# Scan decays from a row in DRAM: cumulative sums broadcast by DMA and masked by GpSimd, in place of products on TensorE

## What was changed

PE now makes the cumulative sums of chunks 1 and 2 a second time, head-major: two products at `cum`, with the 16 columns of dA as weights and the triangle as moving data, into 16 partitions x 128 each. ACT copies them to CUMT (in STD), SP writes CUMT to a scratch in DRAM (16 KB), and for each chunk reads it back in four transfers, each of which broadcasts 2 KB (4 heads x 128) to all 128 partitions of MT. GpSimd adds the mask (f32, `K_MASKT`) in place, four heads at a time (`masked`). ACT takes the exponential in place in MT. `decay_pairs`, its marks, its PSUM banks, `id_b` and `maskT_b` (two of four casts of DVE in each layer of the first block) are gone. The values are the same but for the order of sums.

```diff
+        CUMT = STD[0:16, 0:T].rearrange("p (n t) -> p n t", n=2)
+        cum_rows_out = sem("cumulative_rows_out")
+        cum_rows = nc.dram_tensor("cumulative_rows", (2, 16 * P), F32, kind="Internal").ap()
+        cum_rows_in = [sem(f"cumulative_rows_in{gq}") for gq in range(4)]
-        CASTS = ((id_b, K_ID), (tri_b, K_TRI), (one_b, K_ONE), (maskT_b, K_MASKT))
+        CASTS = ((tri_b, K_TRI), (one_b, K_ONE))
...
+            def cumulative_rows(n):
+                if n == 2:
+                    sp.wait_ge(QM.sem, QM.at("y1"))
+                sp.wait_ge(cum_rows_out, 16)
+                for gq in range(4):
+                    row = cum_rows[n - 1:n, gq * 512:gq * 512 + 512]
+                    sp.dma_start(MT[:, 4 * gq:4 * gq + 4, :].rearrange("p h t -> p (h t)"), row.to_broadcast([P, 512])).then_inc(cum_rows_in[gq], 16)
             for i, start in enumerate(starts):
                 c = XU + i
+                if c == SU + 7:
+                    sp.wait_ge(BM.sem, BM.at("decays"))
+                    with nc.allow_non_contiguous_dma(reason="rows of cumulative sums"):
+                        sp.dma_start(cum_rows.rearrange("n (h t) -> h n t", h=16), CUMT).then_inc(cum_rows_out, 16)
+                elif c == SU + 8:
+                    cumulative_rows(1)
...
             for u in range(8):
+                if u == 1:
+                    cumulative_rows(2)
...
-            def decay_pairs(n, gq):
-                for r in range(4):
-                    dst = psum[:, L_B[n][gq], r * P:(r + 1) * P]
-                    pe.matmul(dst, id_b[:, :], maskT_b[:, :], start=(r == 0), stop=False, skip_group_check=True)
-                    h = n * 16 + gq * 4 + r
-                    mm = pe.matmul(dst, DTX[:, 2, h:h + 1].to_broadcast([P, P]), K[:, K_TRI], start=False, stop=True,
-                                   skip_group_check=True)
-                mm.then_inc(QM.sem, QM.inc(f"l{n}{gq}"))
...
+                    for n in range(2):
+                        mm = pe.matmul(psum[0:16, 7, P + n * P:P + n * P + P], DTX[:, 2, 16 + n * 16:32 + n * 16], K[:, K_TRI],
+                                       start=True, stop=True, skip_group_check=True)
                     mm.then_inc(QM.sem, QM.inc("cum"))
...
-                elif h == 9:
+                elif h == 13:
                     pe.wait_ge(BM.sem, BM.at("tok1"))
-                    for gq in range(3):
-                        decay_pairs(1, gq)
-                elif h == 10:
-                    pe.wait_ge(BM.sem, BM.at("lt10"))
-                    decay_pairs(1, 3)
-                elif h == 13:
                     pe.wait_ge(EM.sem, EM.at("mt13"))
...
                     features(1)
-                    decay_pairs(2, 0)
-                elif h == 21:
+                elif h == 23:
                     pe.wait_ge(EM.sem, EM.at("uly1"))
-                    decay_pairs(2, 1)
-                    decay_pairs(2, 2)
-                    pe.wait_ge(BM.sem, BM.at("lt20"))
-                    decay_pairs(2, 3)
-                elif h == 23:
                     pe.wait_ge(EM.sem, EM.at("mt23"))
...
             def decay_exp(n, gq):
-                act.wait_ge(QM.sem, QM.at(f"l{n}{gq}"))
+                act.wait_ge(HM.sem, HM.at(f"lm{n}{gq}"))
...
-                    ins = act.activation(MT[:, h, :], psum[:, L_B[n][gq], r * P:(r + 1) * P], ACT.Exp,
+                    ins = act.activation(MT[:, h, :], MT[:, h, :], ACT.Exp,
...
                     act.wait_ge(EM.sem, EM.at("cums"))
+                    act.activation(CUMT, psum[0:16, 7, P:3 * P].rearrange("p (n t) -> p n t", n=2), ACT.Copy)
...
+            def masked(n):
+                for gq in range(4):
+                    pool.wait_ge(cum_rows_in[gq], 16 * n)
+                    m = MT[:, 4 * gq:4 * gq + 4, :]
+                    pool.tensor_tensor(m, m, K[:, K_MASKT].unsqueeze(1).to_broadcast([P, 4, P]), ALU.add).then_inc(HM.sem, HM.inc(f"lm{n}{gq}"))
             decayed(0)
+            masked(1)
             decayed(1)
             skipped(1)
...
             pool.tensor_tensor(YTOK[:, :], YTOK[:, :], ZS[:, 0, :], ALU.mult).then_inc(HM.sem, HM.inc("yz1"))
+            masked(2)
             skipped(2)
```

More of the change, by code:

```diff
@@ L190, in build @@
         eps2 = sb("eps2", [P, 1])
-        id_b = sb("id_b", [P, P], BF16)
-        maskT_b = sb("maskT_b", [P, P], BF16)
         tri_b = sb("tri_b", [P, P], BF16)
@@ L1623, in build @@
         W_ORDER = (4, 5, 6, 7, 0, 1, 2, 3)
-        QM = Marks(sem("hybrid_pe"), ["stat", "sum0", "meta_t", "rs_t", "dt_t", "dt", "tok0", "cum", "s0", "tok1", "l10", "l11", "l12",
-                                      "sc_stat0", "l13", "y1", "s1", "sc_stat1", "tok2", "f1", "l20", "l21", "l22", "l23", "sc_stat2",
+        QM = Marks(sem("hybrid_pe"), ["stat", "sum0", "meta_t", "rs_t", "dt_t", "dt", "tok0", "cum", "s0", "tok1",
+                                      "sc_stat0", "y1", "s1", "sc_stat1", "tok2", "f1", "sc_stat2",
                                       "y2", "sc_stat3", "f2", "out0", "out1", "out2",
@@ L1640, in build @@
                    + ["ss_sum", "group", "g_sub", "position", "plan", "t_sub", "comb"])
-        HM = Marks(sem("hybrid_pool"), ["res", "dt_s", "dA", "xdec0", "xdec1", "xd1", "sdec", "yz1", "xd2"])
+        HM = Marks(sem("hybrid_pool"), ["res", "dt_s", "dA", "xdec0", "lm10", "lm11", "lm12", "lm13", "xdec1", "xd1", "sdec", "yz1",
+                                        "lm20", "lm21", "lm22", "lm23", "xd2"])
         TOK_B = (4, 5)
-        L_B = {1: (4, 5, 6, 4), 2: (7, 4, 5, 7)}
         DIAG_B, OFF_B, FEAT_B = (4, 5), (6, 7), (4, 5)
```

## The computation

```python
dA = jnp.moveaxis(dtc * A.reshape(SSD_GROUPS, SSD_HPG), 2, -1)
A_cum = jnp.cumsum(dA, axis=-1)
causal = jnp.tril(jnp.ones((CHUNK, CHUNK), dtype=bool))
seg = A_cum[..., :, None] - A_cum[..., None, :]
Lmat = jnp.exp(jnp.where(causal, seg, -jnp.inf)).astype(dtype)
CB = jnp.einsum('bcqgn,bckgn->bcgqk', Cc, Bc)
y_diag = jnp.einsum('bcgqk,bcgrqk,bckgrp->bcqgrp', CB, Lmat, xdt)
```

## Where the time went without the edit

| | us |
|---|---|
| profiled execution, whole | 1610.64 |
| its span | 1608.8 |
| PE busy | 1562.0 (97%) |
| DVE busy | 1142.4 (71%) |
| ACT busy | 856.6 (53%) |
| POOL busy | 63.4 (4%) |

### One profiled run, no edit

The page is one execution under the profiler, slowest core; times in us unless marked ns, Lnnn a source line. Parts: engine busy times, 40 slices in busy tenths (PEclk is TensorE's granted clock), DMA queues, the critical chain, the costliest instruction groups (busy, mean ns, idle before and its releaser), DMA issues.

```text
span 1608.8 us, 29004 instructions
## 1 busy us (share of the span) xinstructions
PE 1562.0 (97%) x11762; PEld 1460.6 (91%) x11762; DVE 1142.4 (71%) x1446; ACT 856.6 (53%) x1056; POOL 63.4 (4%) x53
## 2 busy tenths in 40 slices
PE   6999999899999999999989999999999989999998
PEld 6999998789999999998878999989999978888886
DVE  7655587776555765569777655578688679889887
ACT  5534454664433643345566433386445467767765
POOL 0000021000000000002100000020220000000000
PEclk9999999999999999999999999999999989999999
DMA  8666744146565576674315555646543759899992
GB/s 272 206 199 183 186 142 125 35 134 209 183 201 183 178 222 196 189 181 131 110 55 182 177 190 183 189 131 186 156 125 112 263 200 358 316 357 324 337 343 102
DMA packets 243813, 311.64 MB, mean 194 GB/s; under 512 B 51972, under 2 KB 183620, under 8 KB 243732
## 3 DMA queue, kind: packets, MB, share of 16 engines
q1 hardware_dynamic: 243120, 309.57, 60.4%
q10 hardware_dynamic: 612, 0.96, 0.2%
HBM read 306.97 MB, written 1.05 MB: 191 GB/s over the span
## 4 chain that ended last, share of the span: by engine, by line
PE 84%; DVE 8%; ACT 4%; DVEq 2%; issue 1%; DMA 1%; SPq 0%; ACTq 0%
PE psum L411 20%; PE psum L412 19%; PE psum L413 19%; PE psum L2744 3%; PE psum L2745 3%; PE psum L2746 3%; DVE unit_low L403 2%; PE psum L2770 2%; PE psum L2771 2%; PE psum L2772 2%; ACT unit_high L397 1%; PE psum L2690 1%; PE psum L924 1%; PE psum L1052 1%; DVEq L2252 1%
## 5 line engine op out<-in xcount | busy, mean ns | idle before, releaser
L403 DVE TENSOR_TENSOR unit_low<-unit_raw,unit_high 128x2048 fp32r<-128x2048 f32 (+1 forms) x186 | 426.0, 2292 | 215.9 <-ACT unit_high L397 215.7
L397 ACT ACTIVATE unit_high<-unit_raw 128x2048 fp32r<-128x2048 f32 (+1 forms) x186 | 346.9, 1869 | 135.9 <-PE psum L413 135.4
L411 PE MATMUL psum<-UH,unit_high 128*128 128x256 f32 x1120 | 319.6, 285 | 8.6 <-DVE UL L457 4.4
L412 PE MATMUL psum<-UL,unit_high 128*128 128x256 f32 x1120 | 316.3, 282 | 0.0
L413 PE MATMUL psum<-UH,unit_low 128*128 128x256 f32 x1120 | 315.9, 282 | 0.0
L2481 DVE TENSOR_TENSOR unit_low<-unit_raw,unit_high 128x2048 fp32r<-128x2048 f32 x96 | 215.5, 2286 | 20.8 <-ACT unit_high L2477 20.6
L411 PEld LDWEIGHTS psum<-UH,unit_high 128*128 128x128 f32 x1120 | 213.3, 190 | 11.8 <-DVE unit_low L403 8.4
L413 PEld LDWEIGHTS psum<-UH,unit_low 128*128 128x128 f32 x1120 | 213.4, 191 | 0.0
L412 PEld LDWEIGHTS psum<-UL,unit_high 128*128 128x128 f32 x1120 | 212.5, 190 | 0.1
L411 PE MATMUL psum<-U2H,unit_high 128*128 128x256 f32 x704 | 197.2, 280 | 1.4 <-DVE U2L L457 1.2
L412 PE MATMUL psum<-U2L,unit_high 128*128 128x256 f32 x704 | 196.3, 279 | 0.0
(11 more groups left out here) (504 smaller groups left out, 2881.6 us busy)
## 6 DMA issues: line engine op xcount, KB each, us to landing
unit_raw<-in_ffn_wg SPq DMA_DIRECT2D x44, 1024.0 KB
unit_raw<-in_ffn_wu SPq DMA_DIRECT2D x44, 1024.0 KB
unit_raw<-in_ffn_wd SPq DMA_DIRECT2D x44, 1024.0 KB
unit_raw<-in_w_in SPq DMA_DIRECT2D x32, 1024.0 KB
unit_raw<-in_expert_w_gate SPq DMA_DIRECT2D x32, 1024.0 KB, 7.4
unit_raw<-in_expert_w_up SPq DMA_DIRECT2D x32, 1024.0 KB, 8.1
unit_raw<-in_expert_w_down SPq DMA_DIRECT2D x32, 1024.0 KB, 6.7
unit_raw<-in_w_out SPq DMA_DIRECT2D x10, 1024.0 KB
```

The lines of the kernel that those rows point to most:

```text
L397: act.activation(high[s][:, 0:w], raw[s][:, 0:w], ACT.Copy).then_inc(unit_high, 1)
L403: dve.tensor_tensor(low[s][:, 0:w], raw[s][:, 0:w], high[s][:, 0:w].bitcast(F32), ALU.subtract).then_inc(unit_low, 1)
L411: pe.matmul(dst, wh, xh, start=start, stop=False, skip_group_check=True)
L412: pe.matmul(dst, wh, xl, start=False, stop=False, skip_group_check=True)
```

## Expected

PE, ACT and DVE were taken to lead by turns, PE's relief counting only until ACT and DVE became later. Sum: -3.5 + 5.1 + 0.45 + 2.8 = +4.9, so 1610.6 + 4.9 = 1615.5 us; range 1610.0 to 1618.5.

## On the chip

About level: a run takes 0.35% more time than it did.

The changed kernel takes 1615.47 us (median of 11 runs, 1613.07 to 1618.27), the kernel before in the same session 1608.03 (11 runs, 1607.46 to 1614.87). The ratio is 1.0035, 95% interval [1.0026, 1.0044]: slower, by 5.6 us with the ratio. The forecast of 1615.5 and its sign came true; its terms less exactly so.

What follows compares the result with a forecast made beforehand.

Steps and rivals of the forecast that it cites:

- First chunk: Up to states(1): of the 5.33 us of products taken off PE, 3.5 us are kept, PE waiting 2.0 for DVE.
- Exponentials from SBUF: ACT ahead of outputs(2): sixteen exponentials read SBUF instead of PSUM, 0.028 us more each, +0.45 us.
- Masks: Chunk 2's four GpSimd additions stop DVE's operations from low(SU+10) to XDT, each paid in full: +5.1 us.
- rival A: DVE's taps pass beside chunk 2's masks: 2.5 us in place of 5.1, total 1612.9 us; chance 0.18.
- Clock: At outputs(2), after PE's stand: 5.6 us of PE work at reduced clock, half of it lost, +2.8 us (bounds 0 and 5.6).
- The tail: From outputs(2) to uly2 and PE's next units: all moves as one piece, nothing added.
- Transfers: DRAM write and broadcast reads of the rows land in time (512 KB in 5.5 us): nothing charged.
- rival D: Chunk 2's rows land very late, near 1220 us, leaving masks in front of the exponentials: +7, 1617.6 us; chance 0.08.
- Rival C: Chunk 2's masks and the clock cost nothing and the first chunk's gain stays: -3.05, 1607.6 us; chance 0.12.

Runs made afterwards that it cites:

- e3_chunk1: Against the changed kernel, only chunk 1's decays come from the DRAM row; chunk 2's are PE's products as before: 1604.91 us, ratio 0.9969.
- e4_chunk2: Against the changed kernel, only chunk 2's decays come from the DRAM row; chunk 1's are PE's products as before: 1617.34 us, ratio 1.0046.
- e5_masks_late: The changed kernel with GpSimd's four mask additions of chunk 2 moved behind skipped(2): 1611.13 us, ratio 1.0016.
- e8_late_filled: The changed kernel with chunk 2's masks behind skipped(2) and twenty dead pairs on PE ahead of outputs(2): 1606.06 us, ratio 0.9989.
- e2_dead_pairs: The changed kernel with chunk 2's sixteen removed pairs of products put back at their places on PE, results unread: 1615.59 us, ratio 1.0038.
- e7_filled: The changed kernel with twenty dead pairs of products on PE where it stands ahead of outputs(2): 1610.92 us, ratio 1.0012.

## Review

### Why the prediction was right, point by point

- **First chunk, -3.5.** Right in size and in its steps. Counted from XDT of chunk 0, states(1) starts 4.05 earlier than before less 0.66 for what is added ahead; forecast were 3.95 and 0.45. MT was ready first, the stop of ACT is gone, STATE runs from 1188.34 to 1190.25, ahead of low(SU+9) at 1191.40, and PE waits 1.92 us for DVE (forecast 2.0). Only YL was stopped in its place (1.71 us for 0.69), which cost nothing, since low(SU+9) waited for ACT behind it. One added product instead of two (e3_chunk1, e4_chunk2) leaves 0.43 of the 0.66: 0.23 each, as taken, and 0.2 that I can't place.
- **Exponentials from SBUF, +0.45.** The price of one was right: sixteen take 4.79 us, 0.30 each against 0.27. Too many were counted: from XDT(2) to MT(2) all that was added is 0.15. ACT makes four of chunk 2's exponentials (1.28 us for 1.14 before), then the high part of a unit, and only the four are in the chain; the other twelve are over at 1231.81, ahead of DVE's products at 1233.59.
- **Masks, +5.1.** The mechanism was right and the size not: 3.8. The taps are stopped, both kinds, so rival A is out. In the trace a mask and a tap take turns: masks start at 1203.16, 1204.46 and 1205.77, tap operations at 1203.28, 1204.73 and 1206.03. The sum had counted each mask in full; between the taps DVE also waits for its own results (0.27 to 0.41 us each in the chain), and I take it that the masks use that time, which no run isolates. The "each mask in full" of the sum is the step that was off. Since yn1 came 1.2 earlier than in the sum, the wait at features(1) was 0.74, not 2.
- **The lock.** By the Trainium skill (SBUF — State Buffer, "SBUF: two separate sides") the pair of ports that DVE and GpSimd share is locked for an operation of DVE with two SBUF inputs or in a two-port mode. The traces agree: SCALAR_TENSOR_TENSOR, with two tensors, went from 1.90 to 3.82, while RECIPROCAL, with one, kept 3.34 beside the masks (e5_masks_late). TENSOR_SCALAR, with one tensor too, went from 0.63 to 2.50; that fits only if it was in a two-port mode, and no row shows the mode.
- **Clock, +2.8.** The step that was mis-sized most. The fall was foreseen, with the stand (7.79 + 1.28 for the forecast 9.6 in two places). The 5.55 us of PE in the earlier trace rows were measured at 0.50, so 2.8 us were lost in them; outputs(2) has 5.6 us at full clock. Half of it is lost only if the clock comes back half way through, and no reason was given for that. In before's trace it was at 0.98 in 22 to 24 us. Here it stayed at 0.50 until outputs(2) was over, and its 5.60 us became 10.62: 5.1 lost from MT(2) to yo2, near the upper bound of 5.6.
- **The tail, 0.** Right: yo2 to UL(2) is 23.0 us in every kernel.
- **Transfers, 0.** Right, but with little to spare: the rows land in 6.3 to 6.4 us (median) where the earlier trace rows had 5.5, and the first mask of chunk 2 waited 0.37 us for one. It cost nothing, since low(SU+10) held the mask until 1202.06 in any case; rival D is out.
- **Rival C** (1607.6) is what e8_late_filled built: -3.05 forecast, -3.10 in the trace, -1.8 by the ratio.

The errors (+0.1, -0.3, -1.3, +2.3) cancel in good part: +5.7 in the trace for +4.9. The sum is near by that luck, not because each term was. That the median met the forecast to 0.03 us is in part luck, since the median of before was 2.7 us lower in that session.

### What to carry to other kernels

Work taken off the fullest engine is worth only what the next engine leaves: here 3.4 of 5.3 us in one place (net of the added products) and nothing in the other, though PE was busy 97%. Where the relief becomes a stand of PE of several us, count the products behind it at half clock, and if they lie on the chain, leave PE its work or give it dead work: here that was worth 5.1 us in the trace, nearly what the whole change lost. Put GpSimd's two-input operations beside an operation of DVE that doesn't stop for them, here RECIPROCAL; the same four additions cost 3.8 or 0.2 us by place alone.

### What the runs showed of the hardware that was not expected

- Ahead of outputs(2) PE stood for 2.98 us in e2_dead_pairs and the clock was at 0.50 behind it; it stood for 1.05 us in e7_filled and the clock was at 1.00. In the changed kernel the clock was at 0.50 for all of outputs(2), 10.6 us in which PE worked without a gap.
- DVE's RECIPROCAL (128x512, 3.34 us) runs beside GpSimd's additions unhindered, and TENSOR_SCALAR on one SBUF tensor is held by them.
- The clock falls in the attention mixers in some executions and not in others, with the same program in the first block (six of the traces). The runs of before spread from 1607.05 to 1614.51 us in one session, with a mean granted clock of 0.996 in the fastest and 0.992 in the longest.
